# A third expert weight buffer, and three block bodies for each parity in the expert loop

## The edit

Three homes in place of two, and expert `e` in home `e` modulo 3. The third home is put together from pieces that are free by then: gate and up from two pieces each, down from four (`e_pieces`); each piece is a DMA of its own, and TensorE waits for all pieces of a part. Small tiles that lay in these pieces move: routing scratch to other tiles, a block's results `e_y` from `z_tm` to partitions 32 to 63 of `v_tm`, the final norm's gain to `scr`. Expert 2 is loaded ahead of the loop, its gate and up after the last logits, its down after the block table. In TensorE's loop three bodies stand for each `p`, six in all.

```diff
-HOMES = 2
+HOMES = 3
...
-        e_home = [(fmf[:, 5120:9216], fmf[:, 9216:13312], hTf[:, 0:4096]), (ringf[:, 0:4096], ringf[:, 4096:8192], fmf[:, 0:4096])]
+        e_pieces = [[[fmf[:, 5120:9216]], [fmf[:, 9216:13312]], [hTf[:, 0:4096]]],
+                    [[ringf[:, 0:4096]], [ringf[:, 4096:8192]], [fmf[:, 0:4096]]],
+                    [[modf[:, 0:3072], hTf[:, 4096:5120]], [modf[:, 4096:7168], fmf[:, 4096:5120]],
+                     [vf_[:, 3072:4096], vf_[:, 4096:5120], tab[:, T_BLK:T_BLK + D], bias_row[:, :]]]]
...
-        e_y = [zf_[0:BT, D * u:D * (u + 1)] for u in range(2)]
+        e_y = [vf_[BT:2 * BT, D * u:D * (u + 1)] for u in range(2)]
...
             sp.wait_ge(*s_tail.pe.at("logits", NT - 1))
             sp.wait_ge(h2_out, 16 * NT)
-            sp.dma_start(e_w[1][2], down_dram[:, 1]).then_inc(dn_in[1], 16)
-
-            sp.wait_ge(*s_route.dve.at("pend"))
+            load(1, 2, 1)
+            load(2, 0, 2)
+            load(2, 1, 2)
+            sp.wait_ge(*s_route.pe.at("rank"))
+            sp.wait_ge(*s_route.dve.at("eb"))
+            load(2, 2, 2)
+            sp.dma_start(last_norm, A["final_norm_g"].partition_broadcast(P)).then_inc(fin_in, 16)
+
+            def next_load(u, e):
+                ended = sp.value_load(pend_i[0:1, bass.ds(e - HOMES, 1)], min_val=1, max_val=2 * PAIRS - 1)
+                for part in range(3):
+                    sp.wait_ge(*s_moe.pe.at(("gate", "up", "down")[part], ended, 1))
...
+                        sp.dma_start(dst, from_).then_inc((ga_in, up_in, dn_in)[part][u], 16)
...
             with sp.Fori(1, NE // HOMES) as i:
                 for u in range(HOMES):
...
+                    next_load(u, i * HOMES + u)
+            for e in range(NE // HOMES * HOMES, NE):
+                next_load(e % HOMES, e)
...
             with pe.Fori(0, PAIRS) as i:
                 for p in range(2):
                     b = i * 2 + p
                     expert = pe.value_load(eb_i[0:1, bass.ds(i * 2 + p, 1)], min_val=0, max_val=NE)
-                    home = pe.snap((expert & 1) + (expert >> 5) * 2)
-                    loads = pe.snap((expert >> 1) * 16 + 16)
-                    with pe.If(home < 1):
-                        block_pe(i, b, p, 0, loads)
-                    pe.end_ifs()
-                    other = pe.snap(((expert + 1) & 1) + (expert >> 5) * 2)
-                    with pe.If(other < 1):
-                        block_pe(i, b, p, 1, loads)
-                    pe.end_ifs()
+                    third = pe.snap((expert * 171) >> 9)
+                    home = pe.snap(expert - third * 3 + (expert >> 5) * 2)
+                    loads = pe.snap(third * 16 + 16)
+                    for u in range(HOMES):
+                        with pe.If(home < 1 if u == 0 else (home & u) > 0):
+                            block_pe(i, b, p, u, loads)
+                        pe.end_ifs()
```

More of the change, by code:

```diff
@@ L219, in program @@
         before = scr[:, 1, (NT + 1) * NE:2 * (NT + 1) * NE].rearrange("p (t e) -> p t e", e=NE)
-        gates = scr[:, 1, 384:394].rearrange("p (t k) -> p t k", k=2)
+        gates = small[:, 32:42].rearrange("p (t k) -> p t k", k=2)
         slot_f = scr[:, 1, 400:410].rearrange("p (t k) -> p t k", k=2)
@@ L231, in program, with e_slice @@
         fmf, modf = flat(fm[:, :, :]), modk[:, :, :, :].rearrange("p c b n -> p (c b n)")
-        e_home = [(fmf[:, 5120:9216], fmf[:, 9216:13312], hTf[:, 0:4096]), (ringf[:, 0:4096], ringf[:, 4096:8192], fmf[:, 0:4096])]
-        e_w = [tuple(h.rearrange("p (k n) -> p k n", n=n) for h, n in zip(homes, (FE, FE, D))) for homes in e_home]
-        vf_, zf_ = v_tm[:, :, :].rearrange("p t n -> p (t n)"), z_tm[:, :, :].rearrange("p t n -> p (t n)")
+        vf_ = vzf
+        e_pieces = [[[fmf[:, 5120:9216]], [fmf[:, 9216:13312]], [hTf[:, 0:4096]]],
+                    [[ringf[:, 0:4096]], [ringf[:, 4096:8192]], [fmf[:, 0:4096]]],
+                    [[modf[:, 0:3072], hTf[:, 4096:5120]], [modf[:, 4096:7168], fmf[:, 4096:5120]],
+                     [vf_[:, 3072:4096], vf_[:, 4096:5120], tab[:, T_BLK:T_BLK + D], bias_row[:, :]]]]
+        def e_slice(u, part, k):
+            width = (FE, FE, D)[part]
+            for piece in e_pieces[u][part]:
+                if k * width < piece.shape[-1]:
+                    return piece[:, k * width:(k + 1) * width]
+                k -= piece.shape[-1] // width
         e_x = [vf_[0:BT, D * u:D * (u + 1)].rearrange("s (q k) -> s k q", k=KD) for u in range(2)]
@@ L237, in program @@
         e_xT = [vf_[:, 2 * D + 256 * u:2 * D + 256 * (u + 1)].rearrange("p (k n) -> p k n", n=BT) for u in range(2)]
-        e_y = [zf_[0:BT, D * u:D * (u + 1)] for u in range(2)]
[L239 to L244, removed]
+        e_y = [vf_[BT:2 * BT, D * u:D * (u + 1)] for u in range(2)]
+        e_h = [vf_[:, 2560 + P * u:2560 + P * (u + 1)] for u in range(2)]
+        e_hT = [vf_[:, 2816 + P * u:2816 + P * (u + 1)].rearrange("p (n s) -> p n s", s=BT) for u in range(2)]
+        big_count = tab[:, T_LVL:T_LVL + NE * THRS].rearrange("p (e m) -> p e m", m=THRS)
+        big_block = bias_row[:, :].rearrange("p (b e) -> p b e", e=NE)
+        in_block = fmf[:, 13312:13312 + 2 * NT * NB].rearrange("p (c b) -> p c b", b=NB)
+        in_row, ebf = scr[:, 2, 0:2 * NT * BT].rearrange("p (c s) -> p c s", s=BT), scr[:, 2, 480:480 + NB]
+        slotm = scr[:, 2, 320:320 + NT * NE].rearrange("p (t e) -> p t e", e=NE)
+        last_norm = scrf[:, 0:D]
         h2d = nc.dram_tensor("h2_rows", (TOK, D), F32).ap()
@@ L431, in keep_rows, with load @@
                 sp.dma_start(h2d[P * t:P * (t + 1), :], h2).then_inc(h2_out, 16)
+            def load(u, part, e):
+                src = down_dram[:, e] if part == 2 else w_dram[part][:, e, :]
+                at = 0
+                for piece in e_pieces[u][part]:
+                    w = piece.shape[-1]
+                    if part == 2:
+                        dst, from_ = piece.rearrange("p (h n) -> p h n", n=D), src[:, at // D:(at + w) // D, :]
+                    else:
+                        dst, from_ = piece, src[:, at:at + w]
+                    sp.dma_start(dst, from_).then_inc((ga_in, up_in, dn_in)[part][u], 16)
+                    at += w
             for t in range(NT - 2):
@@ L435, in _ @@
             sp.wait_ge(*s_mix.dve.at("o", NT - 1))
-            for i in range(2):
-                sp.dma_start(e_home[0][i], w_dram[i][:, 0, :]).then_inc((ga_in, up_in)[i][0], 16)
-            sp.dma_start(e_w[0][2], down_dram[:, 0]).then_inc(dn_in[0], 16)
+            for part in range(3):
+                load(0, part, 0)
             keep_rows(NT - 2)
             sp.wait_ge(*s_tail.pe.at("mix1", NT - 1))
-            for i in range(2):
-                sp.dma_start(e_home[1][i], w_dram[i][:, 1, :]).then_inc((ga_in, up_in)[i][1], 16)
-            sp.dma_start(bias_row[:, :], A["final_norm_g"].partition_broadcast(P)).then_inc(fin_in, 16)
+            load(1, 0, 1)
+            load(1, 1, 1)
             keep_rows(NT - 1)
@@ L446, in _ @@
             sp.wait_ge(h2_out, 16 * NT)
-            sp.dma_start(e_w[1][2], down_dram[:, 1]).then_inc(dn_in[1], 16)
-            sp.wait_ge(*s_route.dve.at("pend"))
+            load(1, 2, 1)
[7 more added lines that the diff above has]
+                ended = sp.value_load(pend_i[0:1, bass.ds(e - HOMES, 1)], min_val=1, max_val=2 * PAIRS - 1)
+                for part in range(3):
+                    sp.wait_ge(*s_moe.pe.at(("gate", "up", "down")[part], ended, 1))
+                    at = 0
+                    for piece in e_pieces[u][part]:
+                        w = piece.shape[-1]
+                        if part == 2:
+                            dst, from_ = piece.rearrange("p (h n) -> p h n", n=D), down_dram[:, bass.ds(e, 1), at // D:(at + w) // D, :].rearrange("p e h n -> p (e h) n")
+                        else:
+                            dst, from_ = piece, w_dram[part][:, bass.ds(e, 1), at:at + w].rearrange("p e n -> p (e n)")
+                        sp.dma_start(dst, from_).then_inc((ga_in, up_in, dn_in)[part][u], 16)
+                        at += w
             with sp.Fori(1, NE // HOMES) as i:
                 for u in range(HOMES):
[L452 to L457, removed]
+                    next_load(u, i * HOMES + u)
+            for e in range(NE // HOMES * HOMES, NE):
+                next_load(e % HOMES, e)
             for t in range(NT):
@@ L1055, in block_pe @@
                 S.begin(b)
-                wg, wu, wd = e_w[u]
                 pe.wait_ge(*M.act.at("xT", b, 1))
-                for n, w_ in enumerate((wg, wu)):
-                    pe.wait_ge((ga_in, up_in)[n][u], loads)
+                for n in range(2):
+                    pe.wait_ge((ga_in, up_in)[n][u], loads * len(e_pieces[u][n]))
                     for k in range(KD):
                         for q in range(QT):
```

(15 more changed lines are left out.)

## What the kernel has to compute

```python
grp_p = jax.nn.softmax(x @ router_group_w + router_group_b, -1)
p_grp, grp = lax.top_k(grp_p, 1)
...
p_in, idx_in = lax.top_k(jax.nn.softmax(in_grp, -1), TOP_K)      # 2 of the 8 of the group
gate = p_grp * p_in / jnp.sum(p_in, -1, keepdims=True)
expert = grp * EXPERTS_PER_GROUP + idx_in
...
def expert_block(args):                  # wg, wu: 1024 x 512, wd: 512 x 1024, per expert
    xi, e = args
    return (jax.nn.silu(xi @ wg[e]) * (xi @ wu[e])) @ wd[e]
```

## Baseline

| | before |
|---|---|
| median of 3 runs (lowest, highest) | 1883.65 us (1879.39, 1887.02) |
| the profiled execution's own time | 1881.62 us |
| its span in the profile | 1879.8 us |
| TensorE matmul busy (share of the span) | 1459.7 us (78%) |
| TensorE weight load busy | 1079.3 us (57%) |
| VectorE, ScalarE, GpSimd busy | 746.6, 600.7, 232.6 us |
| blocks that run (stores of a block's results) | 54 |
| moved by DMA | 294.08 MB |

### Profiler output for the unedited kernel

The page is one execution under the profiler, slowest core; times in us unless marked ns, Lnnn a source line. Parts: engine busy times, 40 slices in busy tenths (PEclk is TensorE's granted clock), DMA queues, the critical chain, the costliest instruction groups (busy, mean ns, idle before and its releaser), DMA issues.

```text
span 1879.8 us, 47971 instructions
## 1 busy us (share of the span) xinstructions
PE 1459.7 (78%) x19736; PEld 1079.3 (57%) x19737; DVE 746.6 (40%) x1838; ACT 600.7 (32%) x1439; POOL 232.6 (12%) x413
## 2 busy tenths in 40 slices
PE   4999999969998488899898466737878766667880
PEld 2655566458887377777776243425656555445660
DVE  3000060135664476767775545441212212111226
ACT  3000024645555455556554022111212211111223
POOL 1000000021110332323330000010101101000112
PEclk9999998979999799999999777759989979777995
DMA  9433307100000000000000300346895999999984
GB/s 354 123 123 130 132 10 263 39 12 18 8 2 1 7 2 2 2 12 3 2 15 8 157 23 11 146 165 223 343 402 216 392 408 400 411 406 401 400 312 173
DMA packets 87159, 294.08 MB, mean 156 GB/s; under 512 B 20504, under 2 KB 33560, under 8 KB 78715
## 3 DMA queue, kind: packets, MB, share of 16 engines
q1 hardware_dynamic: 80270, 272.56, 38.0%
q0 software_dynamic: 4176, 12.72, 2.0%
q10 hardware_dynamic: 2592, 7.08, 1.1%
HBM read 269.27 MB, written 23.07 MB: 156 GB/s over the span
## 4 chain that ended last, share of the span: by engine, by line
PE 32%; DMA 14%; DVE 11%; issue 5%; ACT 2%; DVEq 0%; ACTq 0%; POOL 0%; SPq 0%; POOLq 0%
DMA ring<-in_expert_up 7%; PE ps L1062 7%; PE ps L1074 4%; PE ps L1012 4%; DMA fm<-in_expert_up 3%; PE ps L603 3%; PE ps L612 2%; PE ps L818 2%; PE ps L1045 2%; PE ps L856 1%; DMA hT<-in_expert_down 1%; DMA x<-in_x_sample 1%; DVE ring L1794 1%; PE ps L866 1%; PE ps L1021 1%
## 5 line engine op out<-in xcount | busy, mean ns | idle before, releaser
L527 PE MATMUL ps<-hT,ring 128*128 128x320 f32 x704 | 196.4, 438 | 8.4 <-ACT hT L1274 5.5
L527 PEld LDWEIGHTS ps<-hT,ring 128*128 128x128 f32 x704 | 134.9, 193 | 76.2 <-issue 18.4
L1361 ACT COPY ring<-ps 64x256 f32<-64x256 f32 x300 | 110.1, 367 | 193.4 <-PE ps L603 189.8
L1639 ACT ACT_TABLE_LOAD x54 | 69.3, 1283 | 301.9 <-DVE vz L2224 301.9
L1062 PE MATMUL ps<-fm,vz 128*32 128x128 f32 x3456 | 120.6, 304 | 49.9 <-DMA fm<-in_expert_gate 19.7
L1062 PE MATMUL ps<-ring,vz 128*32 128x128 f32 x3456 | 114.2, 295 | 56.2 <-issue 26.9
L2224 DVE COPY vz<-ps 32x256 f32<-32x256 f32 x216 | 90.3, 418 | 155.6 <-PE ps L1074 150.6
L1062 PEld LDWEIGHTS ps<-fm,vz 128*32 128x32 f32 x3456 | 108.6, 123 | 66.9 <-DMA fm<-in_expert_gate 23.4
L1062 PEld LDWEIGHTS ps<-ring,vz 128*32 128x32 f32 x3456 | 103.6, 119 | 74.1 <-issue 36.8
L1794 DVE COPY_PREDICATED ring<-tab,ps 128x256 f32<-128x256 int32 x150 | 66.8, 445 | 174.1 <-PE ps L612 174.1
L603 PE MATMUL ps<-ring 128*64 128x64 f32 x2400 | 105.6, 233 | 15.6 <-DVE ring L1794 6.0
(11 more groups left out here) (373 smaller groups left out, 2497.3 us busy)
## 6 DMA issues: line engine op xcount, KB each, us to landing
fm<-in_expert_gate SPq DMA_DIRECT2D x16, 2048.0 KB, 17.3
fm<-in_expert_up SPq DMA_DIRECT2D x16, 2048.0 KB, 21.7
hT<-in_expert_down SPq DMA_DIRECT2D x16, 2048.0 KB, 23.4
ring<-in_expert_gate SPq DMA_DIRECT2D x16, 2048.0 KB, 17.3
ring<-in_expert_up SPq DMA_DIRECT2D x16, 2048.0 KB, 21.1
fm<-in_expert_down SPq DMA_DIRECT2D x16, 2048.0 KB, 23.4
x<-in_ada_w SPq DMA_DIRECT2D x8, 2048.0 KB, 11.0
ring<-in_w_in SPq DMA_DIRECT2D x7, 2048.0 KB, 8.0
```

The lines of the kernel that those rows point to most:

```text
L527: m = nc.tensor.matmul(ps[2 * (job % 2) + g][:, 0:HALF], ring[:, u, k, P * ct:P * (ct + 1)], hT[:, k, HALF * g:HALF * (g + 1)], start=k == ...
L1361: then(nc.scalar.copy(r_y[rows, :, rows], ps[0][rows, 0:256].rearrange("p (s n) -> p s n", n=RD)), f"y{k}_{it}")
L1639: nc.scalar.activation(e_h[p], ps[2 + p][:, 0:P], ACT.Silu).then_inc(*S.tick("silu"))
```

## On the chip

Change in run time: +42.8%.

The kernel after takes 2688.84 us (median of 4 runs, 2685.09 to 2692.62) against 1882.9 us (4 runs) before: ratio 1.428, 95% interval 1.424 to 1.432, or 806 us more. The profiled execution took 2685.22 us, its span is 2683.4 us. The forecast was 1940 us with a range to 2010.

The account below looks back on a forecast made before the run. It took TensorE's loop, code refetched each pass, as the bound: 450 us of blocks plus 205 us is 655 us from 1264, ending near 1919 + 42 = 1960 us; partly hidden under weight waits, 1940 us, range 1825 to 2010.

Parts of the forecast that it names:

- dear first visits: TensorE's expert loop: first visits issue for 2.58 and 7.57 us before the block against 0.84 and 0.36 later.
- the six packets of the first passes: Instruction queue, kernel before: six packets, 0.10 MB, while bodies first run; none from 1300 to 1835 us.
- slightly more than even odds: Chance given to six bodies not staying in TensorE's instruction memory; slower by over 0.5% was put at 0.52.
- 7.6 us for each of 27 passes: TensorE's expert loop: instruction packets come again in every pass if six bodies don't stay, 205 us in all.
- 450 us of block work: TensorE's expert loop: 54 blocks at 8.3 us each, to which the 205 us of fetching was added.
- some nine: Instruction packets for six bodies in TensorE's loop, half as much again as any loop seen to stay.
- fetches hidden under weight waits: TensorE's expert loop: part of the refetching overlaps waits for weights, taking the end from 1960 to 1940 us.
- a loop that stays: Strongest rival: six bodies stay resident in TensorE's instruction memory, 1835 us; faster by over 0.5% had 0.40.
- 6.3 MB loaded ahead: Weights for the third home loaded before the expert loop, worth 15.5 us.
- 51 us of pauses in DMA: Expert loop: two stretches at 219 and 214 GB/s lose 30 + 21 us; a third home can refill most.

## Afterwards

### Why the prediction had the direction right and the size wrong

**The main cause.** The change makes TensorE's loop too long to stay in its instruction memory, and its code is then fetched anew in every pass: the kernel takes 2688.84 us in place of 1882.9. The loop grows from four block bodies (about 1,410 instructions, from 169 matmuls and 169 weight loads of a body in the records and some 15 others) to six (about 2,125). From 1250 us to the end the kernel before has 6 instruction packets, all in the first passes; the kernel after has 387, about 11 for each of the 36 passes. TensorE's waits on issue, in which it waits for nothing that the profile shows, rise from 40 to 645 us. Two bodies that never run, put into the kernel before and nothing else changed, took it from 1880.0 to 2759.2 us; with all three homes (buffers for an expert's weights), but bodies shortened until six make about 1,360 instructions, the kernel took 1863.6 us.

**Where the time went.** From the first block to the last, TensorE's loop takes 1148 us where it took 570.5, 578 us more. Of these 605 are waits on issue, 49 are longer matmuls at a lower clock, 4 are waits for VectorE; the waits for weights, 81.5 us before, are gone. That makes 577 us. The rest of the loss, 233 us, comes behind the last block. (The loop starts 7 us earlier than in the kernel before; so the two parts make 811 us and the spans differ by 804.)

**The mechanism and the odds.** The prediction argued from dear first visits (7.57 us before a block, 5.95 us for 3.70 us of matmuls) and from the six packets of the first passes that six bodies might not stay, and then be fetched in every pass. That held. It gave this only slightly more than even odds, because no row showed where the limit lies, so that the direction came out right is little more than a toss-up won. One reading was off: the 5.95 us go with the clock, not with new code as such. In the kernel before those matmuls ran at a granted clock of 0.60, behind a gap of 7.57 us, and the ones of 3.70 us at 1.00.

**The step that failed: 7.6 us for each of 27 passes.** The forecast took the wait of one first visit as the price of a pass, 205 us in all, and added it to 450 us of block work: 16.6 + 7.6 = 24.2 us a pass. In the kernel after, a pass with work takes 42.5 us (1148 us for 27), and the waits on issue alone are 645 us, 23.9 us a pass, over three times the estimate. The empty passes show the price without any work: (2683.4 - 2406.6) / 9 = 30.8 us, with 99 packets in the nine, 11 each; the prediction put the code of six bodies at some nine. A pass doesn't fetch the two bodies that it runs, but roughly the whole loop, packet after packet, also the bodies that it jumps over. With the loop at about 1,750 instructions an empty pass took 26.8 us where a fifth body stood that never ran, and 28.7 us where all six were shorter by a quarter of gate and up; both kernels fetched 321 packets from 1250 us on, about 9 a pass, 2 packets fewer for 360 to 380 instructions fewer. The forecast also took off 20 us for fetches hidden under weight waits; those waits, 81.5 us, vanished whole, but that is small against 645.

**The passes that were left out.** The sum counted 27 passes. The loop has 36, and the nine without blocks cost nothing to be seen as long as the code stayed. They now run on behind the finished output: 233 us of the 804 us between the spans come from them. The row of slices before showed nothing of this, but the loop's bound in the code did.

**The clock.** During the gaps TensorE does nothing, and its granted clock falls: 0.62 in a gap of 21.8 us, 0.72 over the loop against 0.88 before, between the levels of 1.2 and 2.4 GHz (0.5 and 1.0). The same matmuls are busy for 475 us in place of 426, 49 us more. This was no term of the sum at all.

**The gain was oversized too.** The prediction gave a loop that stays 1835 us, 48 us under the kernel before: 15.5 us for 6.3 MB loaded ahead, and most of 51 us of pauses in DMA refilled. With the code short enough, the kernel with three homes was 11.8 us faster than the one with two (1863.6 against 1875.4 us). The pauses weren't refilled: DMA ran at 250, 362 and 268 GB/s in the three stretches from 1265 to 1462 us, against 260, 360 and 276 with two homes. In the last two of them TensorE is busy 82 to 84% of the time with three homes and 79 to 84% with two, and SyncE waits for it to free a home, however many there are. A third one raises the lead of the loads by one expert, once; it doesn't let DMA run on. What the third home won was then mostly given back. Over the loop the waits for weights fell from 80 to 57 us (from 69 to 57 us in the stretch from 1482 to 1720 us), but the waits on issue rose from 27 to 49 us, 13 of these 22 us at the first blocks, as the first visits of more bodies cost more (11.9 us before the third block against 1.8). These figures are of one trace each, which differ by 5 us and not by 11.8, and of kernels with shortened bodies; what each part is worth by itself wasn't isolated.

**Where the limit lies.** About 1,410 instructions stay, about 1,745 don't, and the change from one to the other is mostly a step: one body more that never runs (1,765 instructions) cost 705 us. The Trainium skill (Runtime: NRT & Kernel Launch, "Instruction fetch mechanics") gives TensorE 128 KiB, 2,048 instructions, filled in blocks of 16 KiB (256 instructions) by sequential fetch. The packets of 16.4 KB here agree with the block. The 2,048 instructions don't agree as the length of a loop that stays: loops of about 1,750 were fetched anew in every pass. By the Trainium skill's 256 instructions a block, the 9 and 11 packets of a pass are an estimated 2 more than the code of the loop fills; that they are fetched ahead, past the loop's end, would fit but was not shown. The Trainium skill's section also says that crossing a block boundary is mostly hidden, but that a taken branch to a target out of a window of two blocks stalls. The stall of 645 us here agrees with a cost of branching; the window of two blocks doesn't, as a loop of about 1,410 instructions, by the Trainium skill's 256 an estimated five and a half blocks, ran on without a packet.

### What to carry to other kernels

Count the instructions between a loop's head and its branch back, not only those that a pass runs: in this kernel a TensorE loop of some 1,400 stayed and one of some 1,750 was fetched in each pass, about 9 packets at 2.7 to 3.1 us each where DMA was otherwise idle, also for empty passes and for bodies behind a condition that never holds. Zero packets on the instruction queue in a loop behind its first passes is the sign that it stays; look for it before adding a variant of a body. What helped here was fewer and wider matmuls in a body. And price another buffer by the one fill that it puts ahead (15.5 us here, where 11.8 were measured), not by the pauses of DMA in stretches where the consumer sets the pace.

### What the runs showed of the hardware that was not expected

- Instruction packets come one after another, about one per 2.67 us with DMA otherwise idle (75 in 200 us) and 3.6 us in a gap with weights moving (6 in 21.8 us). In kernels with other code in the loop a packet took 2.86 to 3.10 us on idle DMA. Packets take about 3% of the DMA engines' time and come with gaps of up to 25 us in TensorE's work.
- The cost isn't in proportion to the excess: the fifth body, about 355 instructions, cost 705 us, the sixth another 174 us (1880.0, 2584.9 and 2759.2 us with four, five and six bodies in the loop, four of which can run).
- Bodies that are jumped over are not free of fetches: the nine passes that skip all six took 30.8 us and 11 packets each. The kernel with two bodies that never run was the slowest of all.
